# Expert loop of a mixture-of-experts layer: two pairs of buffers for the split down weights, split at the beginning of a block

## What was changed

`wd_hi` and `wd_lo` become two buffers each, used in turn. ScalarE makes `wd_hi` of block j at the beginning of its part of block j, before the sigmoid, instead of at the end; VectorE makes `wd_lo` of block j after the index, the one-hot rows and the small transposes of block j and before it takes the sigmoid, instead of at the end. ScalarE's wait on `y_ready` is for the down products of two blocks back. `y_low` moves to another address, to make room.

```diff
--- before.py
+++ after.py
@@ -193,13 +193,13 @@
         x_quarters = x1_dram.rearrange("t (q d) -> (t q) d", q=4)
         xgT = [at(f"xgT{j}", (122, 144)[j] * KB, [P, ND, SLOTS]) for j in range(2)]
         ysb = [at(f"ysb{j}", (128 + 8 * j) * KB, [P, NC, D]) for j in range(2)]
-        wd_hi = at("wd_hi", 48 * KB, [P, NF, D], f32r)
-        wd_lo = at("wd_lo", 56 * KB, [P, NF, D], f32r)
+        wd_hi = [at(f"wd_hi{j}", (48 + 16 * j) * KB, [P, NF, D], f32r) for j in range(2)]
+        wd_lo = [at(f"wd_lo{j}", (56 + 16 * j) * KB, [P, NF, D], f32r) for j in range(2)]
         sig = at("sig", 172 * KB, [P, NF, SLOTS])
         h_full = at("h_full", 174 * KB, [P, NF, SLOTS])
         h_hi = [at(f"h_hi{j}", (176 + 4 * j) * KB, [P, NF, 2 * P], f32r) for j in range(2)]
         h_lo = [at(f"h_lo{j}", (178 + 4 * j) * KB, [P, NF, P], f32r) for j in range(2)]
-        y_low = at("y_low", 64 * KB, [64, 2, HALF])
+        y_low = at("y_low", 152 * KB, [64, 2, HALF])
         g2b = at("g2b", 188 * KB, [P, D])
         b2b = at("b2b", 192 * KB, [P, D])
 
@@ -1023,11 +1023,11 @@
                         for f in range(NF):
                             if c:
                                 both = low_of(form(j, 3, slots, slots_before)) + size
-                                for n, b in enumerate((wd_hi, wd_lo)):
+                                for n, b in enumerate((wd_hi[j % 2], wd_lo[j % 2])):
                                     last = mm(bank[h][0:both, :], h_hi[j % 2][:, f, s0:s0 + both], b[:, f, h * HALF:(h + 1) * HALF],
                                               start=f + n == 0, stop=f == NF - 1 and n == 1)
                             else:
-                                for n, (a, b) in enumerate(((h_hi[j % 2], wd_hi), (h_hi[j % 2], wd_lo), (h_lo[j % 2], wd_hi))):
+                                for n, (a, b) in enumerate(((h_hi[j % 2], wd_hi[j % 2]), (h_hi[j % 2], wd_lo[j % 2]), (h_lo[j % 2], wd_hi[j % 2]))):
                                     last = mm(bank[5 + h][:, :], a[:, f, 0:P], b[:, f, h * HALF:(h + 1) * HALF],
                                               start=f + n == 0, stop=f == NF - 1 and n == 2)
 
@@ -1252,6 +1252,9 @@
 
                 for j in range(QUAD):
                     r = j % 2
+                    wait(act, wd_loaded[r], it * 32 + 16 * (j // 2 + 1))
+                    wait(act, y_ready, it * 16 + 4 * (j - 1))
+                    A(wd_hi[r][:, :, :], W[r][:, 4096:6144].rearrange("p (f d) -> p f d", f=NF), ACT.Copy).then_inc(wd_hi_ready, 1)
                     wait(act, gu_ready, it * 4 + (j + 1))
                     wait(act, h_ready_full, it * 4 + j)
                     A(sig[:, :, 0:slots], bank[3][:, 0:NF * SLOTS].rearrange("p (f s) -> p f s", f=NF)[:, :, 0:slots], ACT.Sigmoid).then_inc(sig_ready, 1)
@@ -1262,10 +1265,6 @@
                         act.wait_ge(h_cleared, j + 1)
                     A(h_hi[r][:, :, 0:slots], h_full[:, :, 0:slots], ACT.Copy).then_inc(h_hi_ready, 1)
                     behind(take_y, it, j, slots, slots_before)
-
-                    wait(act, wd_loaded[r], it * 32 + 16 * (j // 2 + 1))
-                    wait(act, y_ready, it * 16 + 4 * j)
-                    A(wd_hi[:, :, :], W[r][:, 4096:6144].rearrange("p (f d) -> p f d", f=NF), ACT.Copy).then_inc(wd_hi_ready, 1)
 
             quad(0, SLOTS, SLOTS)
             act.wait_ge(tables_ready, 1)
@@ -1749,6 +1748,9 @@
                         wait(dve, gu_ready, it * 4 + j)
                         v.transpose(xgT[1 - r][:, :, SHORT:SHORT + LOW],
                                     xg[1 - r][:, 1, 0:D // 4].rearrange("p (i c) -> p c i", c=ND)).then_inc(xgT_rest, 1)
+                    wait(dve, wd_hi_ready, it * 4 + (j + 1))
+                    v.tensor_tensor(wd_lo[r][:, :, :], W[r][:, 4096:6144].rearrange("p (f d) -> p f d", f=NF),
+                                    wd_hi[r][:, :, :].bitcast(f32), ALU.subtract).then_inc(wd_split, 1)
                     wait(dve, sig_ready, it * 4 + (j + 1))
                     chain(v.tensor_tensor(sig[:, :, 0:slots], sig[:, :, 0:slots], bank[3][:, 0:NF * SLOTS].rearrange("p (f s) -> p f s", f=NF)[:, :, 0:slots], ALU.mult), 7)
                     wait(dve, h_ready, it * 8 + 2 * j)
@@ -1761,9 +1763,6 @@
                     v.tensor_tensor(h_lo[r][:, :, :], h_full[:, :, 0:SHORT], h_hi[r][:, :, 0:SHORT].bitcast(f32),
                                     ALU.subtract).then_inc(h_ready, 1 if slots > SHORT else 2)
                     behind(take_y, it, j, slots, slots_before)
-                    wait(dve, wd_hi_ready, it * 4 + (j + 1))
-                    v.tensor_tensor(wd_lo[:, :, :], W[r][:, 4096:6144].rearrange("p (f d) -> p f d", f=NF),
-                                    wd_hi[:, :, :].bitcast(f32), ALU.subtract).then_inc(wd_split, 1)
 
             quad(0, SLOTS, SLOTS)
             dve.wait_ge(tables_ready, 1)
```

## The program it belongs to

```python
def _swiglu(x, wg, wu, wd):
    return jnp.dot(jax.nn.silu(jnp.dot(x, wg)) * jnp.dot(x, wu), wd)

def _moe(x, w_router, router_bias, w_eg, w_eu, w_ed, w_sg, w_su, w_sd):   # x: 1 x 1024 x 1024, float32
    ...
    # top 8 of 64 experts a token; e_flat, tok_flat, g_flat: expert, token and gate of each of 8192 assignments
    order = jnp.argsort(e_flat, stable=True)
    ...
    def expert_block(acc, blk):
        tok_b, gate_b, e = blk
        xb = x_pad[tok_b]
        yb = _swiglu(xb, w_eg[e], w_eu[e], w_ed[e]) * gate_b[:, None].astype(xb.dtype)
        return acc.at[tok_b].add(yb), None
    ...
    y = acc[:T] + _swiglu(xt, w_sg, w_su, w_sd)
    return y.reshape(B, S, D)

def reference(x, ...):
    x = _layer_norm(x, ln0_g, ln0_b)
    for l in range(DEPTH):
        mix = _mixer(x, ...)                       # pooling, sliding-window attention, gates
        x = _layer_norm(ALPHA * x + mix, ln1_g[l], ln1_b[l])
        ffn = _moe(x, ...)
        x = _layer_norm(ALPHA * x + ffn, ln2_g[l], ln2_b[l])
    return x
```

## Baseline

| | us |
|---|---|
| time, median of 3 runs | 1642.52 |
| lowest and highest | 1632.01, 1647.78 |
| the profiled execution: its own time | 1639.8 |
| the profiled execution: span | 1638.0 |
| TensorE busy (PE) | 1483.0 (91%) |
| VectorE busy (DVE) | 949.6 (58%) |
| ScalarE busy (ACT) | 551.6 (34%) |
| GpSimd busy (POOL) | 492.3 (30%) |
| chain that ended last: TensorE | 76% of the span |
| chain that ended last: VectorE, DMA, ScalarE | 10%, 7%, 3% |
| DMA over the span | 335.37 MB, mean 205 GB/s |

### Profiler output for the unedited kernel

How to read it: one execution, slowest core, us unless ns; L and a number is a source line. 1 busy time by engine, 2 the same in 40 slices (tenths; PEclk the granted TensorE clock), 3 DMA queues, 4 the chain that set the end, 5 groups by cost and what they waited for, 6 DMA issues and landing times.

```text
span 1638.0 us, 26910 instructions
## 1 busy us (share of the span) xinstructions
PE 1483.0 (91%) x9518; PEld 1279.6 (78%) x9519; DVE 949.6 (58%) x1854; ACT 551.6 (34%) x891; POOL 492.3 (30%) x309
## 2 busy tenths in 40 slices
PE   4997799999999698779999999999999999999960
PEld 3775577888887576568999988888888899999850
DVE  6335653222127944875656777777777556556537
ACT  4435552111113012104343444444444343343422
POOL 0011140000004837022434444445444323223224
PEclk9999999999999798989999999999999999999985
DMA  4110011111115122448999999999999999999955
GB/s 155 52 39 27 13 33 39 52 52 52 39 51 193 52 84 85 180 165 267 260 292 285 313 317 313 315 316 319 317 321 315 327 354 376 367 368 380 351 150 203
DMA packets 109501, 335.37 MB, mean 205 GB/s; under 512 B 9601, under 2 KB 49055, under 8 KB 93047
## 3 DMA queue, kind: packets, MB, share of 16 engines
q1 hardware_dynamic: 86551, 257.31, 41.5%
q0 software_dynamic: 22880, 77.12, 19.8%
HBM read 282.75 MB, written 51.12 MB: 204 GB/s over the span
## 4 chain that ended last, share of the span: by engine, by line
PE 76%; DVE 10%; DMA 7%; issue 3%; ACT 3%; ACTq 0%; DVEq 0%; POOLq 0%; SPq 0%
PE bank L991 23%; PE bank L736 21%; PE bank L1031 10%; DMA xg<-x_rows,gidx 7%; PE bank L891 5%; PE bank L778 4%; PE bank L1027 4%; PE bank L979 3%; ACT wd_hi L1268 1%; PE bank L974 1%; DVE S_sb L1392 1%; PE bank L933 1%; PE bank L823 1%; DVE XT L1456 1%; DVE small L1395 1%
## 5 line engine op out<-in xcount | busy, mean ns | idle before, releaser
L991 PE MATMUL bank<-xgT,W 128*128 128x148 f32 (+2 forms) x4096 | 515.7, 287 | 1.3 <-ACT xgT L1232 1.2
L991 PEld LDWEIGHTS bank<-xgT,W 128*128 128x128 f32 x4096 | 503.5, 191 | 1.4 <-issue 1.3
L670 POOL DMA_INDIRECT acc_rows<-ysb,sidx x100 | 190.8, 1908 | 439.7 <-DVE ysb L1718 205.5
L736 PE MATMUL bank<-XT,u_hi 128*128 128x512 f32 x768 | 237.1, 390 | 3.4 <-DVE XT L1482 1.8
L1765 DVE TENSOR_TENSOR wd_lo<-W,wd_hi 128x2048 fp32r<-128x2048 f32 x64 | 146.7, 2292 | 114.7 <-ACT wd_hi L1268 114.7
L736 PEld LDWEIGHTS bank<-XT,u_hi 128*128 128x128 f32 x768 | 143.7, 188 | 34.7 <-issue 3.1
L1257 ACT ACTIVATE sig<-bank 128x296 f32<-128x296 f32 (+2 forms) x64 | 26.0, 407 | 374.0 <-PE bank L991 374.0
L1328 DVE TENSOR_TENSOR u_lo<-u_raw,u_hi 128x1024 fp32r<-128x1024 f32 x38 | 50.5, 1336 | 174.7 <-ACT u_hi L1095 174.7
L736 PE MATMUL bank<-XT,u_lo 128*128 128x512 f32 x384 | 149.5, 389 | 0.0
L647 POOL DMA_INDIRECT xg<-x_rows,gidx x77 | 94.9, 1232 | 128.7 <-DVE gidx L1599 119.6
L1268 ACT ACTIVATE wd_hi<-W 128x2048 fp32r<-128x2048 f32 x64 | 122.0, 1906 | 0.9
(11 more groups left out here) (295 smaller groups left out, 2374.9 us busy)
## 6 DMA issues: line engine op xcount, KB each, us to landing
W<-in_w_exp_gate_dram SPq DMA_DIRECT2D x64, 1024.0 KB, 8.9
W<-in_w_exp_up_dram SPq DMA_DIRECT2D x64, 1024.0 KB, 11.2
W<-in_w_exp_down_dram SPq DMA_DIRECT2D x64, 1024.0 KB, 8.7
u_raw<-in_w_in_dram SPq DMA_DIRECT2D x26, 512.0 KB, 4.1
xin<-in_x_dram SPq DMA_DIRECT2D x8, 512.0 KB, 4.6
xh<-in_x_dram SPq DMA_DIRECT2D x8, 512.0 KB, 13.1
x_rows<-xh SPq DMA_DIRECT2D x8, 512.0 KB
acc_rows<-xh SPq DMA_DIRECT2D x8, 512.0 KB, 2.6
```

The source lines that it names most:

```text
L670: gp.indirect_dma_start(out=acc_dram[:, :], out_offset=bass.IndirectOffsetOnAxis(ap=sidx[j][0:size, c:c + 1], axis=0), in_=ysb[j % 2][0:si ...
L736: last = mm(out, (hi, lo)[a][:, cols_of(k)], rhs_of(k, b), start=i + q == 0, stop=i == len(chunks) - 1 and q == 2)
L991: last = mm(bank[3 + q][:, f * SLOTS:f * SLOTS + slots], W[j][:, q * 2048 + c * FF + f * P:q * 2048 + c * FF + (f + 1) * P], xgT[j][:, c, ...
```

## Forecast, written ahead of the run

TensorE sets the pace in long and middle blocks; short blocks add a chain of waits through the gather, with DMA share 1.03. 1642.5 - 2 - 1.5 - 4.3 = 1634.7, about 1635 us, range 1623 to 1645.

## Timing with the edit

Faster: a run takes 0.63% less time than it did.

| | before | after |
|---|---|---|
| median of 15 runs each, us | 1634.95 | 1628.09 |
| lowest and highest, us | 1631.86, 1650.68 | 1623.72, 1631.11 |
| ratio to before, with 95% interval | | 0.9937 [0.9910, 0.9964] |
| the profiled execution, its own time, us | 1639.8 | 1628.63 |
| span of the profiled execution, us | 1638.0 | 1626.8 |

The ratio is 10.3 us of 1635, the difference of the medians 6.9 us: the two do not agree because the kernel before scatters over 19 us from run to run, mostly upwards, and the changed one over 7 (the means are 1638.4 and 1627.6). Every run of the changed kernel was faster than every run of the one before.

A forecast was written before the change was run, and what follows sets the result against it.

The forecast's parts named there:

- the same 7.8 us: Whole kernel: the summed gain of 2 and 1.5 us in the short blocks and 4.3 us at the end.
- their 3.5 us: Short blocks: 2 us back from TensorE's idling, and 1.5 us of a like wait where these blocks begin.
- its 4.3: End of the loop: the last scatter can start at about 1585 instead of 1589.16 us, 4.3 us won.
- Nothing is won in long and middle blocks: Loop's long and middle blocks: TensorE busy 180.00 of 180.00 us, both splits run beside gate/up, so no gain.
- At the end both waits go: Last down product: 5.0 us wait for wd_lo and its slow 5.50 us go, 7.7 us; the scatter leaves 4.3.
- the gather moves by about 0.7 us at first: Short blocks: index about 3.5 us sooner, but an earlier scatter heads GpSimd's queue; 2 us back, 1.5 where they begin.
- A burst of gate, up and down weights: Slower case: scatter and gather land later in full DMA, 1 us in each of 23 short blocks, 1661 us; slower 0.06.
- The scatter that the prediction took as its example, at 1465.93 us: Short block: scatter ahead of the gather on GpSimd's queue, waiting for its forerunner to land; takes 1.60 us.

The follow-up runs named there:

- the order alone: Kernel before, one pair of buffers, wd_hi in its old place; only wd_lo moves behind index, one-hot rows and small transposes: 1634.93 us, ratio 1.0003.

## Looking back

### Why the time fell by 0.6%, and where the prediction held

The main cause: TensorE no longer waits for gathers in the short blocks (8.0 us before, 0 after), and the 5.0 us wait for `wd_lo` ahead of the last down product is gone. Of the ratio 0.9937 [0.9910, 0.9964] about half goes to each. With the split of the last block made once more behind the loop and waited for, the changed kernel took 1631.02 us at 0.9966 [0.9935, 0.9997] of before; without that wait, but with an added VectorE pass in each block, it took 1626.86 on the same chip. So the end of the loop gives some 4 us. The short blocks give about 0.3%, 5 to 6 us by the ratios, with a wide interval of 0.5 to 10.6; by the medians it is 3 to 4.

The figure of 1635 us lies 7 us above the measured one, and that is its base: the prediction took 7.8 us off the median of three runs, 1642.5, where 15 runs have 1634.95, and from there the same 7.8 us lead to 1627.2 against a measured 1628.09. That the whole gain came out so near (7.8 us against 6.9 by the medians and 10.3 by the ratio) is in part luck: the short blocks, where the mechanism was only half seen, gave more than their 3.5 us in the traces and by the ratios, and the end a little less than its 4.3.

Point by point.

- *Nothing is won in long and middle blocks, where TensorE sets the pace.* Held: 180.00 of 180.00 us busy before, 150.00 of 150.00 after, and the middle blocks keep their 14.0 us.
- *At the end both waits go, but the last scatter must wait for the one before it, so 4.3 us are won and not 7.7.* Held, a little too large: from the last sigmoid to the reload of the sums (`accin<-acc_rows`) 22.03 us became 18.56, 3.5 us. The last scatter started 6.92 us after the one before it (1570.62, 1577.54), as soon as that had landed. The product's own slowness went as well: behind 5.0 us of idling it ran at a granted clock of 0.50, the level of 1.2 GHz, and took 5.50 us; now TensorE comes to it without a gap, at 1.00, 2.4 GHz, and the twelve products take 3.0. Made to wait again, it took 5.43 us at 0.50. By that, the trace agrees with the Trainium skill, TensorE: Matmul & The Clock Gate, What's actually happening, where the slow state is the default and activity releases it. But neither the 5.0 us nor the slowness shows in full, since the scatter stands beside them.
- *In the short blocks the gather moves by about 0.7 us at first, because the scatter ahead of it on GpSimd's queue waits for its forerunner; 2 us come back, and 1.5 where these blocks begin.* This is the step that was mis-sized. The gather moved by 4.0 us (from 11.1 to 7.1 us after the preceding sigmoid), because the scatter moved too: it starts 5.3 us after that sigmoid instead of 8.3. I had taken its start as fixed by the DMA, and it was not: before the change 23 of 24 scatters were let go by the landing of the one before, after it 1 of 25. The scatter that the prediction took as its example, at 1465.93 us, was the one in 24 whose wait did not end with such a landing. In the traced pair the short blocks give 9.9 us instead of 3.5: 4.5 in the one block near their beginning where 1.5 had been put down, since behind an idle time of 2.69 us the first down products also ran at a granted clock of 0.50, at 0.63 us each instead of 0.39; and 5.4 in the others instead of 2. Part of that is the traced execution of before, which took 1639.8 us where the median was 1634.95; 5 to 6 us is the better figure for the average run.
- *A burst of gate, up and down weights could make scatter and gather land later, to 1661 us.* It did not come. (It was worked out for 23 short blocks; there are 28.) The down weights themselves land later, 17.7 us after their issue instead of 8.8, and nobody misses them; the gather lands 10.7 us after its issue, 11.5 before. TensorE now waits 1.5 us for up weights, which it did not before; with the down load held back to about its old place it waited 2.9, so the burst is not what brings that. That kernel took 1627.23 us, and the changed one 1628.09; on its own chip its ratio was 0.9966 [0.9948, 0.9983], which does not show a difference from 0.9937 [0.9910, 0.9964] either.

The profile's two wait lines of before read, for what was to go (us in total, times, longest):

```profile
PE bank L979 <- DMA xg<-x_rows,gidx: 8.0, 9, 2.7
...
PE bank L1031 <- DVE wd_lo L1765: 5.0, 1, 5.0
```

What made the gathers late? What GpSimd waited for ahead of its scatters in the short blocks, before (with the least, median and greatest time of an issue in ns) and after:

```profile
L670 POOL DMA_INDIRECT acc_rows<-ysb,sidx x24: 1587/1988/3648, 1294.0 to 1559.1; - x24
...
  DMA acc_rows<-ysb,sidx: 176.8, 23
...
DMA to landing us min/median/max: 9.0/10.4/12.5
```

```profile
L670 POOL DMA_INDIRECT acc_rows<-ysb,sidx x25: 1587/1587/1587, 1290.4 to 1559.3; - x25
...
  DMA acc_rows<-ysb,sidx: 8.4, 1
...
DMA to landing us min/median/max: 6.2/9.9/10.4
```

Each scatter waits for the landing of the one before, and one of them took 10.4 us at the median and up to 12.5, in a block for which TensorE needs 11.1. A scatter that once starts late can hardly catch up, and the gather behind it on the same queue is late as well.

How late a gather may be is a sum. Its rows are transposed right behind the second sigmoid after the one that its issue is counted from, so there are 2 x 11.1 = 22.2 us for issue and landing together. Before the change it was issued 11.1 us after a sigmoid and took 11.5: 22.6 us, just too much, and TensorE waited in 9 blocks. After it, it is 7.1 + 10.7 = 17.8. The one other kernel above 22.2, with the low half right behind the index and one pair of buffers, had 11.9 + 12.1 = 24.0 and waited 17.1 us; the six others came to 17.7 to 20.7 and waited 1.6 us at most.

I read the wide spread of the kernel before (1631.86 to 1650.68) as this chain, caught up in some runs and not in others: two traced executions with one pair of buffers and late scatters took 1639.8 and 1654.1 us with 8.0 and 17.1 us of waits for gathers, and every other traced kernel, with at most 14 of 24 scatters held, had at most 1.6 us and a spread of at most 7.4 us. The six fastest of the 15 runs of the kernel before lie at 1631.86 to 1632.76 us, some 4 us above the median of the changed one, which is what the end of the loop gives; by that the short blocks gain little or nothing against such a run. The reading rests on one trace a kernel; a run of the kernel before that took 1632 us was not traced.

Which part of the change does it? Three single causes were put up, and none is the only one. The index ahead of `wd_lo`, with one pair of buffers, removed the waits for gathers (0 us, 306.7 us for the short blocks), but brought 3.8 us of waits for up weights, and gave 1634.93 us, a ratio of 1.0003 [0.9978, 1.0029]. With `wd_lo` still ahead of the index, but two pairs of buffers and the early split, there were no waits either (304.8 us, ratio 0.9977 [0.9962, 0.9992]), although the gather went out 1.1 us later than before the change: it landed 8.5 us after its issue. The down load right behind gate and up is not needed, and an added pass that lengthened the scatter's issue to 2.9 us did not bring the waits back. So either the order or the two pairs with the early split keep TensorE from waiting for gathers, and only kernels with two pairs were also faster than before. Two pairs and the early split were not tried apart. The new address of `y_low` was not tried alone either; it is used for rows beyond 128, which short blocks do not have. Why a late gather lands in 8.5 to 10.9 us with two pairs and in 11.5 to 12.1 with one stays open.

### What to carry to other kernels

When a gather or scatter waits for its forerunner, look at how many of these waits end with a landing: if it is nearly all of them, and one takes about as long as a block, the chain of transfers runs beside the compute at the same pace, and 3 us of earlier start may be worth more than they seem or vary from run to run. Then add up when such a transfer is issued and how long it takes to land, and hold the sum against the time until its data is used: here 22.6 us against 22.2. A stage's idle time in one trace (8.0 of 314.2 us here) need not be that of the usual run; before the gain of a change is sized by it, hold the traced execution's own time against the median of many runs: three were not enough here, 1642.5 where 15 gave 1634.95. At the end of a loop, what overlapped with the next block stands alone; taking it away is worth only what the next thing beside it, here the scatter before the last, lets through.

### What the runs showed of the hardware

A VectorE pass with two inputs in SBUF holds up GpSimd's issue of an indirect DMA. Alone a scatter's issue took 1.59 us; begun 1.08 us into a pass of 2.29 us it took 2.67, begun 0.95 us in it took 2.80: in both cases it ended 1.46 us after the pass did. The gather showed the same beside `wd_lo` where that stood right behind the one-hot rows (the order alone):

```profile
1293.72 2.29 DVE L1723 TENSOR_TENSOR wd_lo<-W,wd_hi 128x2048 fp32r<-128x2048 f32 x1
1294.23 2.65 POOL L647 DMA_INDIRECT xg<-x_rows,gidx  x1 [0.30 <-issue]
...
1305.52 2.29 DVE L1723 TENSOR_TENSOR wd_lo<-W,wd_hi 128x2048 fp32r<-128x2048 f32 x1
1305.85 2.83 POOL L647 DMA_INDIRECT xg<-x_rows,gidx  x1 [0.30 <-issue]
```

It takes 1.00 us alone and ended 0.87 us behind the pass, both times. The Trainium skill, SBUF — State Buffer, Who interferes with whom, has such a pass contend with a GpSimd instruction that reads SBUF, and the trace agrees; the same section also tells of a probe in which a tensor_tensor did not stall a DMA, and for indirect DMAs these runs show the opposite.

TensorE's granted clock fell in short waits too: behind 2.69 us of idling within the loop the first down products ran at 0.50, behind 5.0 and 5.4 us at the end all twelve did.

A DMA share of 1 does not say that the DMA gives all it can: over the short blocks it was 1.00 with 354 GB/s before, 1.02 with 365 after, and 0.99 with 341 GB/s in the run that waited most.
